# Where the rows of the next block's modulation are multiplied: VectorE's running sum, or ScalarE ahead of a tree of sums

**Profiler page.** How to read it: one execution, slowest core, us unless ns; L and a number is a source line. 1 busy time by engine, 2 the same in 40 slices (tenths; PEclk the granted TensorE clock), 3 DMA queues, 4 the chain that set the end, 5 groups by cost and what they waited for, 6 DMA issues and landing times. The chain is left out here.

```text
span 2924.6 us, 41671 instructions
## 1 busy us (share of the span) xinstructions
PE 2582.9 (88%) x16649; PEld 1942.9 (66%) x16649; DVE 2061.0 (70%) x2800; ACT 925.0 (32%) x981; POOL 409.4 (14%) x214
## 2 busy tenths in 40 slices
PE   5999888778999989996999997998873999999991
PEld 3444888547888754663788875886563788888870
DVE  6580576788776638536878667985844799999983
ACT  2201111121221022422222003333211677777761
POOL 0000000100000020000000000000002366666642
PEclk8999999999999999999999998998995999999995
DMA  5210222316654270201656323321314799999962
GB/s 188 86 58 18 92 77 75 131 51 197 191 174 136 86 261 31 73 30 57 204 178 195 121 80 109 100 73 43 144 50 181 283 360 370 365 363 356 355 240 103
DMA packets 241389, 459.55 MB, mean 157 GB/s; under 512 B 30966, under 2 KB 193294, under 8 KB 225897
## 3 DMA queue, kind: packets, MB, share of 16 engines
q1 hardware_dynamic: 220344, 432.09, 42.4%
q0 software_dynamic: 14368, 23.79, 2.4%
q10 hardware_dynamic: 6546, 1.79, 0.3%
HBM read 457.49 MB, written 30.56 MB: 167 GB/s over the span
## 5 line engine op out<-in xcount | busy, mean ns | idle before, releaser
L49 PE MATMUL ffn_bank<-ffn_xT_high,ffn_wi_high 128*128 128x512 f32 x704 | 278.5, 396 | 12.6 <-DVE ffn_wi_low L43 5.6
L50 PE MATMUL ffn_bank<-ffn_xT_low,ffn_wi_high 128*128 128x512 f32 x704 | 277.3, 394 | 0.0
L398 DVE SCALAR_TENSOR_TENSOR ffn_nsum<-ffn_nw,ffn_cond,ffn_nsum 128x256 f32<-128x256 f32 x336 | 162.9, 485 | 12.0
L49 PEld LDWEIGHTS ffn_bank<-ffn_xT_high,ffn_wi_high 128*128 128x128 f32 x704 | 133.7, 190 | 43.7 <-DVE ffn_wi_low L43 6.2
L43 DVE TENSOR_TENSOR moe_g_low<-moe_g,exp_g_high 128x4096 fp32r<-128x4096 f32 x32 | 141.7, 4427 | 29.8 <-ACT exp_g_high L2991 29.8
L2917 POOL DMA_INDIRECT expert_rows<-exp_ys,exp_to_row x32 | 155.7, 4866 | 45.1 <-issue 44.3
L2991 ACT CAST exp_g_high<-moe_g 128x4096 fp32r<-128x4096 f32 x32 | 116.3, 3635 | 113.0 <-PE exp_p_g L51 83.4
L50 PEld LDWEIGHTS ffn_bank<-ffn_xT_low,ffn_wi_high 128*128 128x128 f32 x704 | 133.4, 189 | 27.8
L43 DVE TENSOR_TENSOR moe_u_low<-moe_u,exp_u_high 128x4096 fp32r<-128x4096 f32 x32 | 141.6, 4425 | 13.4 <-ACT exp_u_high L2991 13.4
L49 PE MATMUL ffn_bank<-ffn_wo_high,ffn_act_high 128*128 128x512 f32 x352 | 138.4, 393 | 4.8 <-DVE ffn_wo_low L43 4.8
L43 DVE TENSOR_TENSOR moe_d_low<-moe_d,exp_d_high 128x4096 fp32r<-128x4096 f32 x32 | 141.4, 4418 | 0.0
(11 more groups left out here) (644 smaller groups left out, 6202.4 us busy)
## 6 DMA issues: line engine op xcount, KB each, us to landing
moe_g<-in_w_e_gate SPq DMA_DIRECT2D x32, 2048.0 KB, 10.1
moe_u<-in_w_e_up SPq DMA_DIRECT2D x32, 2048.0 KB, 10.2
moe_d<-in_w_e_down SPq DMA_DIRECT2D x32, 2048.0 KB, 9.6
ffn_nw<-in_ada_w SPq DMA_DIRECT2D x24, 1024.0 KB
ffn_nw<-in_w_ada SPq DMA_DIRECT2D x24, 1024.0 KB
stay_z<-in_ffn_w_in SPq DMA_DIRECT2D x44, 512.0 KB, 5.3
ffn_wi<-in_ffn_w_in SPq DMA_DIRECT2D x44, 512.0 KB, 5.2
ffn_wo<-in_ffn_w_out SPq DMA_DIRECT2D x44, 512.0 KB, 3.2
```

Of the source, the lines that this page charges most:

```text
L49: nc.tensor.matmul(out, w[0], x[0], start=start, stop=False, **kw)
L50: nc.tensor.matmul(out, w[0], x[1], start=False, stop=False, **kw)
L398: nc.vector.scalar_tensor_tensor(out=total, in0=nw[:, b, k, :], scalar=cond[:, k:k + 1], in1=total, op0=ALU.mult, op1=ALU.add).then_inc(s[ ...
```

**Starting point.**

- time, median of 3 runs: 2931.57 us (2926.72 to 2937.78)
- the profiled execution: time / span: 2926.32 us / 2924.6 us
- TensorE (PE) busy: 2582.9 us, 88%
- VectorE (DVE) busy: 2061.0 us, 70%
- ScalarE (ACT) busy: 925.0 us, 32%
- running sum over the rows (L398), 128x256, x336: 162.9 us, 485 ns each
- first row times its condition (L395), 128x256, x48: 348 ns each

**Reference program.**

```python
cond = jax.nn.silu(c)
mod = cond @ ada_w[i] + ada_b[i]                  # [1024] @ [1024, 6144]
...
def _swiglu(h, w_in, w_out):                      # h [512, 1024], w_in [1024, 2 * 2816]
    gate, up = jnp.split(h @ w_in, 2, axis=-1)
    return (jax.nn.silu(gate) * up) @ w_out
...
y = _swiglu(x * (1 + sc2) + sh2, ffn_w_in[i], ffn_w_out[i])
x = _layernorm(DEEPNORM_ALPHA * x + (1 + gt2) * y, ln_g[i, 1], ln_b[i, 1])
```

**Modification.** ScalarE multiplies the 8 rows of each piece by their condition, in place, in 8 operations (`scale_piece`). VectorE waits for that instead of for the load, and sums the 8 rows by three additions of 1024, 512 and 256 elements on each partition. In ScalarE's list `scale_piece` for piece n+4 stands in step n, behind `cast_in` for the weights of step n+2 and behind `next_row`; VectorE's list keeps its order.

```diff
--- before.py
+++ after.py
@@ -157,7 +157,8 @@
         bank = [room.ps(f"bank{i}", [P, HALF]) for i in range(8)]
         names = """v_loaded affine_loaded gt_loaded xT_psum xT_done xT_split hidden sil_done act_done down_used
                    y_psum steps root var_done normed wi_highs wi_split wo_gated wo_highs wo_split act_steps
-                   cond_loaded sig_done cond_done nsteps nsum_done n_psum nrow_done nsum_biased nsum_high"""
+                   cond_loaded sig_done cond_done nsteps nsum_done n_psum nrow_done nsum_biased nsum_high
+                   cond_gated nw_scaled"""
         s = {n: room.sem(n) for n in names.split()}
         wi_loaded = [room.sem(f"wi_loaded{i}") for i in range(2)]
         wo_loaded = [room.sem(f"wo_loaded{i}") for i in range(WO_RING)]
@@ -327,6 +328,17 @@
                 nc.scalar.activation(sig[:, :], cond[:, :], ACT.Sigmoid).then_inc(s["sig_done"], 1)
                 cast_in(1, 1)
 
+                def scale_piece(p, b):
+
+                    act.wait_ge(nw_loaded[b], per_piece(p, 32, b))
+                    for k in range(KD):
+                        last = nc.scalar.activation(nw[:, b, k, :], nw[:, b, k, :], ACT.Copy, scale=cond[:, k:k + 1])
+                    last.then_inc(s["nw_scaled"], 1)
+
+                act.wait_ge(s["cond_gated"], 1)
+                scale_piece(0, 0)
+                scale_piece(1, 1)
+
                 def pair(i, more):
                     for h in range(2):
                         act.wait_ge(s["hidden"], i * 4 + (2 * h + 1))
@@ -336,10 +348,13 @@
                             act.wait_ge(s["hidden"], i * 4 + (2 * h + 2))
                             cast_in(i * 2 + (h + 2), h)
                         if isinstance(i, int) and i == 0:
-                            next_row(2 * h, 0)
-                            next_row(2 * h + 1, 1)
+                            for b in range(2):
+                                next_row(2 * h + b, b)
+                                scale_piece(2 * h + b + 2, b)
                         else:
                             next_row(i * 2 + h + 2, h)
+                            if more:
+                                scale_piece(i * 2 + (h + 4), h)
 
                 pair(0, True)
                 with act.Fori(1, PAIRS - 1) as i:
@@ -390,14 +405,13 @@
 
                 def next_piece(p, b):
 
-                    dve.wait_ge(nw_loaded[b], per_piece(p, 32, b))
+                    dve.wait_ge(s["nw_scaled"], p + 1)
                     total = nsum[:, b, :]
-                    nc.vector.tensor_scalar(total, nw[:, b, 0, :], cond[:, 0:1], None, ALU.mult).then_inc(s["nsteps"], 1)
-                    for k in range(1, KD):
-                        dve.wait_ge(s["nsteps"], p * KD + k)
-                        nc.vector.scalar_tensor_tensor(out=total, in0=nw[:, b, k, :], scalar=cond[:, k:k + 1], in1=total,
-                                                       op0=ALU.mult, op1=ALU.add).then_inc(s["nsteps"], 1)
-                    dve.wait_ge(s["nsteps"], p * KD + KD)
+                    for n, width in enumerate((KD // 2, KD // 4)):
+                        nc.vector.tensor_tensor(nw[:, b, 0:width, :], nw[:, b, 0:width, :], nw[:, b, width:2 * width, :], ALU.add).then_inc(s["nsteps"], 1)
+                        dve.wait_ge(s["nsteps"], p * 3 + n + 1)
+                    nc.vector.tensor_tensor(total, nw[:, b, 0, :], nw[:, b, 1, :], ALU.add).then_inc(s["nsteps"], 1)
+                    dve.wait_ge(s["nsteps"], p * 3 + 3)
                     nc.vector.tensor_tensor(total[0:1, :], total[0:1, :], nbias[:, b, :], ALU.add).then_inc(s["nsum_biased"], 1)
                     dve.wait_ge(s["nsum_biased"], p + 1)
                     nc.vector.tensor_copy(nsum_high[:, b, :], total).then_inc(s["nsum_high"], 1)
@@ -413,7 +427,7 @@
                 dve.wait_ge(s["gt_loaded"], 16)
                 link(nc.vector.tensor_scalar(gt[:, :], gt[:, :], 1.0, None, ALU.add))
                 dve.wait_ge(s["sig_done"], 1)
-                link(nc.vector.tensor_tensor(cond[:, :], cond[:, :], sig[:, :], ALU.mult))
+                nc.vector.tensor_tensor(cond[:, :], cond[:, :], sig[:, :], ALU.mult).then_inc(s["cond_gated"], 1)
                 next_piece(0, 0)
                 next_piece(1, 1)
 
```

**Forecast.** TensorE bounded the up-projection steps, but a loop of waits would overtake it: 63 us in 18 steps plus some 8 in the first, 71 us a part, 142 for both, plus a little for the clock: 3080 us, range 3030 to 3125.

**Effect.** Change in run time: +6.8%.

The kernel became slower: 3127.94 us (3125.64 to 3135.38) against 2929.31 us, medians of four executions each (the 2931.57 above is of three); the ratio, of the means, is 1.0677 with a 95% interval of 1.0646 to 1.0708. That is 198.6 us more. The profiled execution has a span of 3123.9 us.

The account below looks back on a forecast made before the run.

Parts of the forecast that it names:

- TensorE bounds the up-projection steps, and VectorE's relief gains nothing: Up-projection steps: TensorE busy 119.1 of 120 us, 11.3 us a step; taking about 1.6 us a step off VectorE gains nothing.
- a loop from the request of the weights to their subtraction becomes the longest path: Up-projection steps: 18.5 us from the end of step n until step n+2 may start; two steps take 29.6 us.
- the lower clock costs "a few more microseconds": Up-projection steps: a lower granted clock, once TensorE idles in every step, may cost a few more microseconds.
- my 3.5 us a step: Steady up-projection steps: 14.8 us each instead of 11.3, in 18 steps, 63 us for each feed-forward part.
- the first steps add "some 8 us": First steps of each feed-forward part, where two pieces are done in each: some 8 us more.
- The strongest way to a faster kernel, weights landing early enough to hide the scaling: Scaling stays hidden, only stalls on the first pieces shrink, time ends near 2920 us; chance of faster 0.03.
- the 142 of the sum: Both feed-forward parts: 71 us more for each, from 63 us in 18 steps and some 8 in the first steps.

**Why the prediction was right about the loop and too low by 48 us.**

The main cause of the 198.6 us is the place of the scaling in ScalarE's list: behind the cast of the weights that VectorE is to subtract next. VectorE works through its list in order, and the sum that needs the scaling stands ahead of that subtraction. With the scaling moved ahead of the cast, and all operations kept, the kernel took 2929.4 us, 0.9987 of the time before (0.9966 to 1.0009); as changed it took 3127.9. The prediction had this loop; what failed in it are two terms of its sum, the clock and the first steps, both put too low.

The steps of the prediction, one by one:

- **That TensorE bounds the up-projection steps, and VectorE's relief gains nothing: right.** VectorE's busy time fell by 69 us, 1.4 for each of 48 pieces (I had put 1.6, where my own terms give 1.5). In the kernel with the scaling moved ahead of the cast it fell by about as much (1996.2 us busy instead of 2061.0), and the time did not differ from before.
- **That a loop from the request of the weights to their subtraction becomes the longest path: right, and its sum nearly.** I had put 18.5 us from a step's end to the start of the step after next, from terms for landing, cast, scaling, additions and subtraction, and 29.6 us for two steps. One turn in the changed kernel's trace took 18.0 us from the request to the start (779.36 to 797.32), and the six behind it in the first part 17.8 to 18.2. With extra matmuls keeping the clock up, two steps took 29.8 us. With seven of the eight scalings left out, two steps became 2.8 us shorter, and the scaling of a piece was 2.8 us shorter. By the terms: landing 6.1 us (6.5 assumed), storing a row 0.8 (1.0), scaling 3.3 (3.2), additions to the start of the subtraction 3.6 (3.6). The half microsecond too much covered a part of what the clock cost.
- **That the lower clock costs "a few more microseconds": mis-sized.** Behind each long wait of the steady steps TensorE's matmuls started 0.43 us apart instead of 0.23, for 3.2 to 6.1 us, so every second step took about 13.4 us (797.32 to the next request at 810.77) instead of 11.1. Two steps thus took 31.4 us, 15.7 each, not 14.8. Over the 17 steady steps the loss was 71.5 us in the first feed-forward part and 72.7 in the second; my 3.5 us a step gives 59.5 in each. That is 25 us too little for both parts, and I had added some 6 for the clock. Keeping TensorE busy through its waits with matmuls that nobody reads brought a step back to 14.9 and took 20 us off the whole kernel, so the clock accounts for most of the 25.
- **That the first steps add "some 8 us": the other mis-sized term.** The first four of them lost 27.6 us in the first part and 25.5 in the second, where my sum has 11.5 (the 8, and 3.5 for the one of them that I counted as steady); that is 30 us too little for both parts. The sum went by ScalarE's and VectorE's lists alone. In the first steps, where two pieces are done in each, TensorE's own list has the sums over the partitions for both pieces ahead of the next step, and they wait for VectorE's sums: TensorE stood idle 40.5 us ahead of them, against 12.8 before. With VectorE's subtraction put ahead of its sum, the steady steps came back to before (532 matmuls in 120 us, before 529), yet those first steps still took 67.7 us against 50.2, and TensorE stood idle 42.8 us ahead of the sums over the partitions: 30 us more than before, of the 31 that the two parts still lost. SyncE's list holds back the next weights by the same sum: in the changed kernel the weights of step 3 were requested at 690.93, right behind rows requested at 689.80, when the sum of piece 3 had ended. That these two lists hold the first steps is read from the traces; no run moved either of them alone.

25 and 30 us are 55 of the 56 us by which the measured 198.6 exceeds the 142 of the sum. With the 6 us that I had added for the clock, the forecast of 3080 stayed 48 us below the measured 3127.9.

- **The strongest way to a faster kernel, weights landing early enough to hide the scaling: not so.** In the steady steps ScalarE waited for the weights every time, about 11 and 4.7 us in turn (11.07 at 785.42, 4.74 at 796.61), and went on to the scaling only behind them.

**What to carry to other kernels.**

Moving work to an idle engine also moves a wait, into the list of the engine that takes the result: before the move, write down what stands ahead of the new operation in its own list, and what stands behind its consumer in the other. Here a third of a microsecond of slack in a loop through a transfer, a cast and a subtraction was all there was (the subtraction ended at 806.75, TensorE started on its result at 807.10), and 3.3 us of scaling that could have been done during the transfer went behind it instead, and 3.6 us of sums with it. When the longest path becomes such a loop, count the start-up steps with every list that waits for the moved work's result, TensorE's and the request queue's as well, and ask what the clock does behind each new wait.

**What the runs showed of the hardware.**

The granted clock fell within a steady loop of waits. In the changed kernel it was 0.90 on average in the 120 us from 720, and 1.00 in the same window before. Behind TensorE's wait of 5.74 us the matmuls of 512 columns started 0.427 us apart (ten of them from 765.92 to 770.19), from about 770.9 on 0.23. The Trainium skill, on the page "TensorE: Matmul & The Clock Gate" (section "Wait — 56ns, not 53.3ns?"), gives 426.7 ns for 512 columns at 1.2 GHz; the trace agrees with 0.427.

A scaling of 128x256 by a factor for each partition took ScalarE 493 ns, and eight in a row 3.31 us, 0.40 us apart. I had estimated 0.4 each from the 0.35 us of a plain copy of a row, and the spacing, not the duration of one, is what the sum needs. The Trainium skill's page "ScalarE: Activation LUTs" (section "What ACT_TABLE_LOAD costs") gives 186 ns and 0.833 ns an element, 93 ns more for an operand that differs by partition, and an overlap of 93 ns in a row; the estimate by that page is 492 ns for one and 399 ns from one to the next. The trace agrees with both.
